# Down products of four feed-forward stages in joint form: first four output tiles between the gate chunks, the other four at the stage's end

## The chip, the cores and the metric

One core of a Trainium2 chip runs the whole program. The metric is the device time of one launch in microseconds. Three runs of the kernel before took 2083.48, 2086.43 and 2087.23 us; the median is 2086.43.

## The reference

Two blocks in a row on a 256 x 1024 activation, float32. The first block has mixers and a mixture of experts; the change does not touch it. The second has two layers, and each layer is

```
x = x + 0.5 * swiglu(rmsnorm(x, ln_ffn1[l]), w_ffn1_gu[l], w_ffn1_down[l])
x = x + mixer(rmsnorm(x, ln_mix[l]))
x = x + 0.5 * swiglu(rmsnorm(x, ln_ffn2[l]), w_ffn2_gu[l], w_ffn2_down[l])

def swiglu(h, w_gu, w_down):
    g, u = split(h @ w_gu)            # 1024 -> 2 x 2816
    return (silu(g) * u) @ w_down     # 2816 -> 1024
```

So there are four feed-forward stages. The kernel names them f10, f20, f11 and f21, and the mixers m0 and m1; they run in the order f10, m0, f20, f11, m1, f21.

## The kernel before

**Layout.** Activations lie transposed: features on the 128 partitions, the 256 tokens (T) along the free axis. x is 8 tiles of 128 features; the hidden layer is 22 tiles (2816 / 128), worked on in 11 groups of two. The residual x is updated in four quarters of two tiles; "x s q" is the event that quarter q of stage s has been added.

**Precision.** Each float32 operand is split into a high and a low part of the matmul's own format: ScalarE casts (hi, L1211), VectorE subtracts (lo, L1622). A product is three terms: w_hi x_hi + w_hi x_lo + w_lo x_hi. There are two forms of it:
- the triple (L537 to L540): three matmuls with a moving operand of 256 columns, all into one half of a PSUM bank;
- the joint form (split_products, L585): x_hi and x_lo stand side by side, one matmul of 512 columns takes w_hi with both (L594), and one of 256 takes w_lo with x_hi (L597). The two halves of a bank are added later, by whoever empties it.

Before the change the gate and up products use the joint form and the down products the triple.

**Weights.** All dense weights come in chunks of 128 x 2048 floats (1 MB), in one fixed order (dense_chunks, L89), into a ring of six slots; the sync engine's queue loads a chunk when the one six places earlier has been split (L2357). The split halves have three places (w_halves, L230): hi of a chunk waits until TensorE has used the chunk three places earlier (L1203). A stage has 11 gate chunks g, 11 up chunks u and 11 down chunks d; TensorE works in the order g0 u0 g1 u1 d0 g2 u2 d1 ... g10 u10 d9 d10. A down chunk is two hidden tiles by all eight output tiles, and banks 4 to 7 collect all eight output tiles over the whole stage, two to a bank. Gate products use banks 0 and 1, up products 2 and 3; `claim` (L524) makes TensorE wait until what a bank held has been read.

**Queues.** Every engine runs its own list in order, written out by hand. In a feed-forward stage ScalarE (ffn, L1457) does, for a group n: hi of a chunk, the copy of one half of the gate product (part, L1474), hi, silu, part of the up product, hi, the cast of the hidden tile (hid_hi, L1485). VectorE (ffn, L2085) does: lo, the join of the two halves of the gate bank (joined, L2101), its scaling by the inverse root mean square (L2106), lo, the same for up, lo, the product of the two (L2111) and its low part (L2116). In f10 VectorE also normalises x itself after group 1 (x_final, L2078): the norm that ends the first block.

**The end of a stage.** TensorE takes the last down chunk in four steps, one for each quarter of x. VectorE adds a quarter to x as its step ends (add_to_x, L1655); ScalarE multiplies x by the next stage's gain into h_hi (gained, L1219), VectorE makes h_lo (less, L1631); ScalarE then squares x for the next norm (L1248). A mixer's first products go into banks 1 and 2, and take tiles 0 to 3 of h first (L627). The feed-forward stage that follows a mixer or another feed-forward stage begins with tiles 0 to 5 of gate chunk 0 and then takes tiles 6 and 7 (split_by_rows, L600).

Of the kernel before, what the change touches and what calls it, by code (L numbers as in the profile page):

```python
# [12 lines left out]
P = 128  # L13
D = 1024
# [15 lines left out]
D_FF = 2816  # L30
GF = 2
N_GRP = D_FF // P // GF
HD = 64
N_Q, N_KV = 8, 2
N_HEADS = N_Q + N_KV
# [53 lines left out]
def dense_chunks():  # L89


    def cols(n, l, c0, w=CHUNK):
        return lambda f: of_rows(f(n, l)[:, c0:c0 + w])

    def of_rows(w):
        return w.reshape(-1, P, w.shape[1]).swapaxes(0, 1).reshape(P, -1)

    def wide(n, l, c0, half):
        return lambda f: of_rows(f(n, l)[half * D // 2:(half + 1) * D // 2, c0:c0 + 2 * CHUNK])

    def rows(n, l, g):
        return lambda f: of_rows(f(n, l)[g * GF * P:(g + 1) * GF * P])
# [15 lines left out]
    ffn_order = [("g", 0), ("u", 0), ("g", 1), ("u", 1)]  # L118
    for n in range(N_GRP):
        ffn_order += [("d", n)] + ([("g", n + 2), ("u", n + 2)] if n + 2 < N_GRP else [])  # L120
    for l in range(2):
        for s, w in ((f"f1{l}", "w_ffn1"), (f"m{l}", None), (f"f2{l}", "w_ffn2")):
            if w:
                for kind, g in ffn_order:
                    piece = rows(w + "_down_2", l, g) if kind == "d" else cols(w + "_gu_2", l, g * CHUNK + (D_FF if kind == "u" else 0))
# [40 lines left out]
def build(nc, a, out, known):  # L166
# [40 lines left out]
    def k_view(ap, n):  # L207
# [35 lines left out]
    hid_halves = [[place(f"hid_{h}{i}", GF * T, F32R, ring3_at + 4 * (2 * i + j) * GF * T)[0]  # L243
                   for j, h in enumerate(("hi", "lo"))] for i in range(2)]
# [276 lines left out]
    def pe_program(_):  # L521
# [506 lines left out]
        def ffn(s):  # L1028
# [13 lines left out]
                if g == 0 and not mean_in:  # L1042
                    square_mean(s, 7)

            def down(g):

                key, x = (s, "d", g), hid_halves[g % 2]
                w = weights(key)
                PE.wait_ge(remainder, "hid", s, g)
                last = g == N_GRP - 1  # L1050
                steps = [(f, k) for f in range(GF) for k in range(KD)]
                if last:
                    steps = [(f, k) for q in range(4) for f in range(GF) for k in (2 * q, 2 * q + 1)]
                    PE.wait_ge(remainder, key, 1)
                for n, (f, k) in enumerate(steps):
                    PE.wait_ge(remainder, key, f)
                    ins = triple(bank[4 + k // 2][:, (k % 2) * T:(k % 2 + 1) * T], [v[:, f, k, :] for v in w],
                                 [h[:, f * T:(f + 1) * T] for h in x], g == f == k % 2 == 0, False, skip_group_check=True)
                    if last and n % 4 == 3:
                        ins.then_inc(products.up(key, "q", n // 4), 1)  # L1060
                    elif not last and k == KD - 1:
                        ins.then_inc(products.up(key, f), 1)

            gate_up_of(0)
            for g in range(1, N_GRP):
                gate_up_of(g)
                if g == 1:
                    for q in range(4):
                        claim(4 + q, vec, "x", s, q)
                down(g - 1)  # L1070
            down(N_GRP - 1)

        def mix(l):
            s = f"m{l}"
# [108 lines left out]
    def used(key, f):  # L1183

        if by_rows(key) and key[1] in (0, 1) or key[0][0] == "m" and key[1] == 2:
            return key, 1
        if key[1] == "d" and key[2] == N_GRP - 1:
            return key, "q", 3
        if key[1] in ("wp", "wa"):
            return "branch", key[0], int(key[1] == "wa"), 2 * key[2] + 1  # L1190
        return key, f


    def act_program(_):
# [262 lines left out]
        def ffn(s):  # L1457
# [22 lines left out]

            def hid_hi(n):
                ACT.wait_ge(vec, "hid", s, n)
                if n >= 2:
                    ACT.wait_ge(products, (s, "d", n - 2), 1)
                S.copy(hid_halves[n % 2][0], hid_f[n % 2]).then_inc(rounded.up("hid", s, n), 1)  # L1485

            last = N_GRP - 1
            hi((s, "g", 1))
# [3 lines left out]
            if s == "f10":  # L1492
                rms_final()
            rms_later(s, 7)
            hi((s, "d", 0))
# [12 lines left out]
            if s != "f21":  # L1508
                after = STAGES[STAGES.index(s) + 1]
                if after[0] == "m":  # L1510
                    hi((after, 0))
                    hi((after, 1))
                else:
                    hi((after, "g", 0))
                for q in range(4):
                    gained(after, q)
                squares(after)

        def rms_final():
# [98 lines left out]
    def dve_program(_):  # L1618
# [466 lines left out]
        def ffn(s):  # L2085
# [22 lines left out]
            def hidden(n):  # L2108
                DVE.wait_ge(acted, "silu", s, n)
                DVE.wait_ge(vec, "up", s, n)  # L2110
                V.tensor_tensor(hid_f[n % 2], silu_f[n % 2], hid_f[n % 2], ALU.mult).then_inc(vec.up("hid", s, n), 1)  # L2111
                if n == 0:
                    lo((s, "d", 0), (0,))
                DVE.wait_ge(rounded, "hid", s, n)
                DVE.wait_ge(vec, "hid", s, n)
                V.tensor_tensor(hid_halves[n % 2][1], hid_f[n % 2], hid_halves[n % 2][0].bitcast(F32),  # L2116
                                ALU.subtract).then_inc(remainder.up("hid", s, n), 1)

            last = N_GRP - 1
            sum_squares(s)  # L2120
# [14 lines left out]
                scaled("gate", 0)  # L2135
            scaled("up", 0)
            hidden(0)
            lo((s, "d", 0), (1,))
            for n in range(1, N_GRP):
                if n > 1:  # L2140
                    lo((s, "d", n - 1))
                joined("gate", n)
                scaled("gate", n)
                lo((s, "d", n) if n == last else (s, "g", n + 1))
                joined("up", n)
                scaled("up", n)
                if n < last:
                    lo((s, "u", n + 1))
                hidden(n)
                if s == "f10" and n == 1:  # L2150
                    x_final()
            key = (s, "d", last)
            if s != "f21":
                after = STAGES[STAGES.index(s) + 1]
                lo((after, 0) if after[0] == "m" else (after, "g", 0))
            for q in range(4):
# [4 lines left out]
            if s != "f21":  # L2161
                less(after, 3)

        def head_norm(s):

# [417 lines left out]
```

## Time and profile before

| | us |
|---|---|
| median of three runs | 2086.43 |
| profiled execution | 2086.7 |
| its span | 2084.8 |
| TensorE busy | 1851.9 (89% of the span) |
| VectorE busy | 993.1 (48%) |
| ScalarE busy | 694.7 (33%) |
| mean traffic | 299 GB/s |

The span is cut into 40 equal slices; a digit is the busy share of a slice in tenths, for GB/s the number itself:

```profile
PE   9987767677998876667689999999999999999999
DVE  5622110111672111011167668876668667787665
ACT  6310000000651000000055455554446445465443
DMA  9899999999979999999975544545555554445551
```

The left half is the first block, in which DMA is full; the second block begins at about 1060 us, and there TensorE is full. Of the second block f10 takes about 1060 to 1251 us, m0 to 1384, f20 to 1574, f11 to 1760, m1 to 1893 and f21 to the end.

A matmul's record is longer than its share of the engine's time, since matmuls are pipelined: the spacing from start to start is what one costs.

### The profile page before, as it was taken

How to read it: one execution, taken by the hardware profiler on the slowest of the kernel's cores; microseconds unless marked ns; L12 is line 12 of the kernel's file. 1: busy time of each engine (PE TensorE's matmuls, PEld its weight loads, DVE VectorE, ACT ScalarE, POOL GpSimd, SP SyncE). 2: the span in 40 equal slices, each digit the busy share in tenths (PEclk: the TensorE clock that was granted, in tenths of full speed). 3: DMA queues.
4: the chain of work that ended last, by engine and by line, in shares of the span. 5: the costliest groups of instructions: out<-in, count | busy, mean ns of one | idle time of the engine just before them, and what ended most of it. 6: DMA issues, size and time to landing. Idle time of an engine off the chain costs nothing.

```text
span 2084.8 us, 32887 instructions
## 1 busy us (share of the span) xinstructions
PE 1851.9 (89%) x14626; PEld 1477.2 (71%) x14628; DVE 993.1 (48%) x1402; ACT 694.7 (33%) x1041; POOL 39.2 (2%) x46
## 2 busy tenths in 40 slices
PE   9987767677998876667689999999999999999999
PEld 7944433343894442334469999999999999999998
DVE  5622110111672111011167668876668667787665
ACT  6310000000651000000055455554446445465443
POOL 0000000000000000000000003000000000300000
PEclk9999989999999998998999999999999999999999
DMA  9899999999979999999975544545555554445551
GB/s 398 341 407 429 430 431 430 429 430 424 401 319 418 430 430 430 430 430 430 425 301 211 183 181 162 183 161 203 190 193 180 184 182 173 175 159 203 196 187 41
DMA packets 64083, 622.47 MB, mean 299 GB/s; under 512 B 7104, under 2 KB 7232, under 8 KB 14400
## 3 DMA queue, kind: packets, MB, share of 16 engines
q1 hardware_dynamic: 63936, 620.30, 73.9%
q8 instruction: 118, 1.93, 0.3%
q14 instruction: 29, 0.24, 0.0%
HBM read 619.23 MB, written 1.05 MB: 298 GB/s over the span
## 4 chain that ended last, share of the span: by engine, by line
PE 71%; DMA 19%; DVE 5%; ACT 2%; SPq 2%; issue 1%; DVEq 0%; ACTq 0%
PE ps L594 14%; PE ps L538 10%; PE ps L540 10%; PE ps L539 10%; PE ps L597 7%; PE ps L857 7%; DMA dense_ring<-in_moe_w_down 7%; DMA expert_ring_a<-in_moe_w_down 5%; PE ps L848 5%; DMA work<-in_moe_w_down 3%; PE ps L837 3%; PE ps L873 3%; DMA spare_place<-in_moe_w_down 2%; SPq L2400 2%; DMA expert_ring_b<-in_moe_w_down 2%; DVE w_lo L1622 1%
## 5 line engine op out<-in xcount | busy, mean ns | idle before, releaser
L1622 DVE TENSOR_TENSOR w_lo<-dense_ring,w_hi 128x1024 fp32r<-128x1024 f32 x390 | 460.3, 1221 | 43.8 <-ACT w_hi L1211 42.7
L1211 ACT CAST w_hi<-dense_ring 128x1024 fp32r<-128x1024 f32 x390 | 389.0, 1047 | 26.8 <-PE ps L540 26.1
L594 PE MATMUL ps<-h_both,w_hi 128*128 128x512 f32 x1344 | 337.3, 393 | 0.4 <-DVE work L2101 0.4
L594 PEld LDWEIGHTS ps<-h_both,w_hi 128*128 128x128 f32 x1344 | 241.9, 189 | 44.5 <-DVE work L2101 1.2
L1968 DVE TENSOR_TENSOR work<-work,ps 128x256 f32<-128x256 f32 x32 | 13.5, 421 | 474.5 <-ACT work L1402 474.5
L538 PE MATMUL ps<-hid_hi,w_hi 128*128 128x256 f32 x704 | 199.3, 283 | 0.6 <-DVE hid_lo L2116 0.6
L539 PE MATMUL ps<-hid_lo,w_hi 128*128 128x256 f32 x704 | 199.2, 283 | 0.0
L540 PE MATMUL ps<-hid_hi,w_lo 128*128 128x256 f32 x704 | 199.2, 283 | 0.0
L597 PEld LDWEIGHTS ps<-h_both,w_lo 128*128 128x128 f32 x1344 | 183.4, 190 | 13.1
L538 PE MATMUL ps<-h_both,w_hi 128*128 128x256 f32 x656 | 188.5, 287 | 0.4 <-DVE h_both L1628 0.3
L597 PE MATMUL ps<-h_both,w_lo 128*128 128x256 f32 x1344 | 187.4, 282 | 0.0
L540 PE MATMUL ps<-h_both,w_lo 128*128 128x256 f32 x656 | 185.6, 283 | 0.0
L539 PE MATMUL ps<-h_both,w_hi 128*128 128x256 f32 x656 | 185.6, 283 | 0.0
L1402 ACT ACTIVATE work<-ps 128x256 f32<-128x256 f32 x32 | 12.3, 383 | 475.9 <-PE ps L848 475.9
L848 PE MATMUL ps<-expert_ring_a,work 128*32 128x256 f32 x1216 | 110.8, 435 | 51.2 <-DMA expert_ring_a<-in_moe_w_up 24.4
L857 PE MATMUL ps<-dense_ring,work 128*32 128x512 f32 (+1 forms) x400 | 132.8, 595 | 22.0 <-DMA expert_ring_b<-in_moe_w_down 11.9
L2101 DVE TENSOR_TENSOR work<-ps,work 128x512 f32<-128x512 f32 x87 | 60.0, 690 | 168.1 <-ACT work L1474 168.0
L538 PEld LDWEIGHTS ps<-hid_hi,w_hi 128*128 128x128 f32 x704 | 135.2, 192 | 0.8 <-ACT work L1474 0.8
L539 PEld LDWEIGHTS ps<-hid_lo,w_hi 128*128 128x128 f32 x704 | 135.2, 192 | 0.0
L540 PEld LDWEIGHTS ps<-hid_hi,w_lo 128*128 128x128 f32 x704 | 135.2, 192 | 0.0
L538 PEld LDWEIGHTS ps<-h_both,w_hi 128*128 128x128 f32 x656 | 125.8, 192 | 1.8 <-DVE h_both L1628 0.8
L1474 ACT COPY work<-ps 128x512 f32<-128x512 f32 x87 | 50.9, 585 | 225.6 <-PE ps L597 225.6
(313 smaller groups left out, 2942.8 us busy)
## 6 DMA issues: line engine op xcount, KB each, us to landing
dense_ring<-in_dense SPq DMA_DIRECT2D x203, 1024.0 KB, 4.8
expert_ring_b<-in_moe_w_up SPq DMA_DIRECT2D x20, 2048.0 KB, 40.4
expert_ring_a<-in_moe_w_gate SPq DMA_DIRECT2D x19, 2048.0 KB, 43.0
expert_ring_a<-in_moe_w_up SPq DMA_DIRECT2D x19, 2048.0 KB, 42.3
dense_ring<-in_moe_w_down SPq DMA_DIRECT2D x17, 2048.0 KB, 34.9
dense_ring<-in_moe_w_gate SPq DMA_DIRECT2D x17, 2048.0 KB, 40.0
expert_ring_b<-in_moe_w_down SPq DMA_DIRECT2D x14, 2048.0 KB, 45.3
dense_ring<-in_moe_w_up SPq DMA_DIRECT2D x14, 2048.0 KB, 39.8
```

The costliest lines, as they stand in the source:

```text
L538: mm(o, w[0], x[0], start=start, stop=False, **kw)
L539: mm(o, w[0], x[1], start=False, stop=False, **kw)
L540: return mm(o, w[1], x[0], start=False, stop=stop, **kw)
L594: mm(bank[b + f], w[0][:, f, k, :], h_pairs[:, k, :], start=k == 0, stop=False)
L597: ins = mm(bank[b + f][:, 0:T], w[1][:, f, k, :], h_halves[0][:, k, :], start=False, stop=k == KD - 1)
L837: ins = mm(bank[b][:, (k % 4) * P:(k % 4 + 1) * P], h_tok[:, tt * D + k * P:tt * D + (k + 1) * P], pick[:, tt * P:(tt + 1) * P], start=tt ...
L848: ins = mm(bank[2 + pr][c:c + CAP, m * half:(m + 1) * half], xs[:, k, (2 * pr + x) * CAP:(2 * pr + x + 1) * CAP], w[:, k, hf * half:(hf + ...
L857: return mm(bank[b][r0:r0 + CAP, cols], hidT[pr][:, c:c + CAP], w[:, parts, f, :], start=f == 0, stop=f == FE - 1)
L873: ins = mm(bank[b][:, j * T:(j + 1) * T], y_slots[:, (2 * q + j) * P:(2 * q + j + 1) * P], spread, start=True, stop=True)
L1211: S.copy(half_of(key, f, 0), tile_of(slot(key), key, f)).then_inc(rounded.up(key, f), 1)
L1622: V.tensor_tensor(half_of(key, f, 1), tile_of(slot(key), key, f), half_of(key, f, 0).bitcast(F32), ALU.subtract).then_inc(remainder.up(key ...
L2101: V.tensor_tensor(two(to), ps[:, b:b + 2, 0:T], two(part_f[kind]), ALU.add).then_inc(vec.up("joined", s, kind, n), 1)
```

## The change

The down products take the joint form. For that the hidden tiles stand as pairs (high, low) for the whole stage (hid_pairs), 22 of them, in place of a double buffer. An output tile in the joint form needs a whole bank, and only banks 4 to 7 are free while gate and up run, so the down weights are cut in two:
- d chunks: four hidden tiles by output tiles 0 to 3. d0 to d4 come after each second group, d5 (only two hidden tiles, half a chunk) near the end.
- e chunks: eight hidden tiles by two output tiles (4 and 5 for e0 to e2, 6 and 7 for e3 to e5); e2 and e5 hold six hidden tiles. They use banks 0 to 3, after the last up product.

TensorE's order in a stage is now g0 u0 g1 u1 g2 u2 d0 g3 u3 g4 u4 d1 ... g10 u10 d4 e0 e1 d5 e2 e3 e4 e5: 34 chunks in place of 33.

The diff, cut to its core:

```diff
+LAST_OF_FFN = [("e", 0), ("e", 1), ("d", N_GRP // 2), ("e", 2), ("e", 3), ("e", 4), ("e", 5)]
...
     for n in range(N_GRP):
-        ffn_order += [("d", n)] + ([("g", n + 2), ("u", n + 2)] if n + 2 < N_GRP else [])
+        ffn_order += [("g", n), ("u", n)] + ([("d", n // 2 - 1)] if n and n % 2 == 0 else [])
+    ffn_order += LAST_OF_FFN
...
(TensorE)
-            def down(g):
...
+            def first_columns(j):
+                key = (s, "d", j)
+                w = [k_view(m, D // 2) for m in w_halves[halves_of[key]]]
+                if j == 0:
+                    for dt in range(4):
+                        claim(4 + dt, vec, "x", s, dt // 2)
+                for h in range(2 if 4 * j + 4 <= N_F else 1):
+                    fs = (2 * h, 2 * h + 1)
+                    PE.wait_ge(remainder, "hid", s, 2 * j + h)
+                    PE.wait_ge(rounded, key, h)
+                    for dt in range(4):
+                        for f in fs:
+                            mm(bank[4 + dt], w[0][:, f, dt * P:(dt + 1) * P], hid_pairs[:, 4 * j + f, :], start=j == f == 0,
+                               stop=False, skip_group_check=True)
+                    PE.wait_ge(remainder, key, h if 4 * j + 4 <= N_F else 1)
+                    for dt in range(4):
+                        for f in fs:
+                            ins = mm(bank[4 + dt][:, 0:T], w[1][:, f, dt * P:(dt + 1) * P], hid_pairs[:, 4 * j + f, 0:T],
...
+            def last_columns(i):
+                key = (s, "e", i)
+                w = weights(key)
+                c, r = divmod(i, E_ROWS)
+                ks = range(min(KD, N_F - r * KD))
+                for f in range(2):
+                    if r == 0:
+                        claim(2 * c + f, vec, "x", s, 2 + c)
+                    PE.wait_ge(rounded, key, f)
+                    for k in ks:
+                        PE.wait_ge(remainder, "hid", s, (r * KD + k) // GF)
+                        mm(bank[2 * c + f], w[0][:, f, k, :], hid_pairs[:, r * KD + k, :], start=r == k == 0, stop=False,
...
(ScalarE: the loop over the groups, and the end)
             for n in range(1, N_GRP):
-                if n > 1:
-                    hi((s, "d", n - 1))
                 part("gate", n)
-                hi((s, "d", n) if n == last else (s, "g", n + 1))
+                hi((s, "d", n // 2 - 1) if n % 2 == 0 else (s, "g", n + 1))
                 silu(n)
                 part("up", n)
-                if n < last:
+                if n % 2:
                     hi((s, "u", n + 1))
+                elif n < last:
+                    hi((s, "g", n + 1))
+                else:
+                    hi((s, "e", 0))
                 hid_hi(n)
+                if n % 2 == 0:
+                    hi((s, "u", n + 1) if n < last else (s, "e", 1))
+            after = after_of(s)
+            hi((s, "d", N_GRP // 2))
+            hi((s, "e", 2))
+            if after:
+                gained(after, 0)
+                gained(after, 1)
+            hi((s, "e", 3))
+            hi((s, "e", 4))
+            if after:
+                gained(after, 2)
+            hi((s, "e", 5))
+            if after:
+                for key in [(after, 0), (after, 1)] if after[0] == "m" else [(after, "g", 0)]:
+                    hi(key)
+                gained(after, 3)
                 squares(after)
...
(VectorE: the same order of lo in the loop; the end)
+            lo((s, "d", N_GRP // 2))
+            lo((s, "e", 2))
+            for q in range(2):
+                DVE.wait_ge(products, (s, "d", N_GRP // 2), 1)
+                add_both(s, q)
+                if after:
+                    less(after, q)
+            lo((s, "e", 3))
+            lo((s, "e", 4))
+            DVE.wait_ge(products, (s, "e", 2), 1)
+            add_both(s, 2)
+            if after:
+                less(after, 2)
+            lo((s, "e", 5))
+            if after:
                 lo((after, 0) if after[0] == "m" else (after, "g", 0))
-            for q in range(4):
-                DVE.wait_ge(products, key, "q", q)
-                add_to_x(s, q, 4 + q, 0.5)
-                if s != "f21" and q:
-                    less(after, q - 1)
-            if s != "f21":
+            for f in range(2):
+                DVE.wait_ge(products, (s, "e", 5), f)
+                add_tile(s, f)
+            if after:
                 less(after, 3)
+        def add_both(s, q):
...
+            b, x = (4, 6, 0)[q], pair(xT, q)
+            seq(V.scalar_tensor_tensor(x, ps[:, b:b + 2, 0:T], 0.5, x, ALU.mult, ALU.add))
+            V.scalar_tensor_tensor(x, ps[:, b:b + 2, T:2 * T], 0.5, x, ALU.mult, ALU.add).then_inc(vec.up("x", s, q), 1)
...
+        def add_tile(s, f):
...
+            x = xT[:, 6 + f, :]
+            seq(V.scalar_tensor_tensor(x, bank[2 + f][:, 0:T], 0.5, x, ALU.mult, ALU.add))
+            ins = V.scalar_tensor_tensor(x, bank[2 + f][:, T:2 * T], 0.5, x, ALU.mult, ALU.add)
+            ins.then_inc(vec.up("x", s, *((3,) if f else (3, "first"))), 1)
```

`seq` makes VectorE wait until the operation has ended before the next one starts. The final norm of f10 stays where it was, behind group 1's hidden tile.

## Rows read from the trace of the kernel before

**Rows 1.** Window in f10: PE, PEld, DVE, ACT, POOL busy, clock, DMA share, GB/s:

```profile
1100.00:1240.00 140.00, 140.00 (x928) 128.91 (x927) 95.40 (x107) 66.06 (x83) 0.00 (x0) 1.00 0.52 189
```

**Rows 2.** Waits of PE from 1055 us on: total us, times, longest:

```profile
PE ps L555 <- DVE work L2062: 0.7, 1, 0.7
PE ps L538 <- DVE hid_lo L2116: 0.6, 1, 0.6
PE ps L594 <- DVE work L2101: 0.4, 2, 0.2
PE ps L608 <- DVE h_both L1636: 0.2, 1, 0.2
```

**Rows 3.** Timeline of PE in f10: start us, us, line, tiles, count:

```profile
1092.65 2.00 PE L594 MATMUL ps<-h_both,w_hi 128*128 128x512 f32 x8
...
1095.44 2.00 PE L594 MATMUL ps<-h_both,w_hi 128*128 128x512 f32 x8
...
1103.82 0.28 PE L538 MATMUL ps<-hid_hi,w_hi 128*128 128x256 f32 x1
...
1109.58 2.00 PE L594 MATMUL ps<-h_both,w_hi 128*128 128x512 f32 x8
```

**Rows 4.** Timeline of PE at f20's first chunk:

```profile
1384.47 3.79 PE L608 MATMUL ps<-h_both,w_hi 128*128 128x512 f32 x16
...
1388.09 2.08 PE L612 MATMUL ps<-h_both,w_lo 128*128 128x256 f32 x16
```

**Rows 5.** Timeline of f10's start, three engines (in brackets: idle before, releaser):

```profile
1078.33 0.42 DVE L2071 TENSOR_TENSOR work<-work,ps 128x256 f32<-128x256 f32 x1
...
1085.97 2.00 ACT L1211 CAST w_hi<-dense_ring 128x1024 fp32r<-128x1024 f32 x2
...
1086.82 0.36 PE L538 MATMUL ps<-hid_hi,w_hi 128*128 128x256 f32 x1 [0.60 <-DVE hid_lo L2116]
```

**Rows 6.** Timeline of DVE in f10, from group 1's gate join:

```profile
1087.72 0.68 DVE L2101 TENSOR_TENSOR work<-ps,work 128x512 f32<-128x512 f32 x1
1088.44 0.69 DVE L2106 TENSOR_TENSOR work<-work,rinv 128x512 f32<-128x512 f32 x1
...
1094.92 0.69 DVE L2111 TENSOR_TENSOR work<-work 128x512 f32<-128x512 f32 x1
1096.30 0.69 DVE L2116 TENSOR_TENSOR hid_lo<-work,hid_hi 128x512 fp32r<-128x512 f32 x1 [0.69 <-ACT hid_hi L1485]
1096.90 1.75 DVE L2080 RECIPROCAL work<-work 128x256 f32<-128x256 f32 x1
...
1101.86 2.35 DVE L1622 TENSOR_TENSOR w_lo<-dense_ring,w_hi 128x1024 fp32r<-128x1024 f32 x2
```

**Rows 7.** Timeline at the ends of f10 and m0:

```profile
1250.81 0.40 PE L538 MATMUL ps<-w_hi,h_both 128*128 128x512 f32 x1
1251.01 0.69 DVE L1659 SCALAR_TENSOR_TENSOR xT<-ps,xT 128x512 f32<-128x512 f32 x1
...
1385.39 0.91 ACT L1230 ACTIVATE h_both<-xT,small 128x256 fp32r<-128x256 f32 x2 [4.69 <-DVE xT L1659]
1385.94 0.88 DVE L1636 SCALAR_TENSOR_TENSOR h_both<-xT,small,h_both 128x256 fp32r<-128x256 f32 x2 [0.58 <-ACT h_both L1230]
```

**Rows 8.** Timeline of PE behind waits in the first block, and one window:

```profile
402.91 5.23 PE L848 MATMUL ps<-expert_ring_a,work 128*32 128x256 f32 x64 [6.02 <-DMA expert_ring_a<-in_moe_w_up]
...
452.91 3.66 PE L848 MATMUL ps<-expert_ring_a,work 128*32 128x256 f32 x64 [0.92 <-DMA expert_ring_a<-in_moe_w_gate]
...
489.13 3.39 PE L837 MATMUL ps<-work,hT 128*128 128x128 f32 x28 [2.65 <-DVE work L1964]
494.81 1.18 PE L837 MATMUL ps<-work,hT 128*128 128x128 f32 x4 [2.28 <-issue]
...
489.13:492.50 3.37, 3.37 (x28) 3.20 (x28) 0.00 (x0) 0.59 (x1) 0.00 (x0) 1.00 1.03 435
494.81:496.00 1.19, 1.19 (x6) 1.19 (x6) 0.00 (x0) 0.00 (x0) 0.00 (x0) 0.53 0.90 386
```

More of the change, by code:

```diff
@@ L99, in wide, with first_columns, last_columns @@
         return lambda f: of_rows(f(n, l)[half * D // 2:(half + 1) * D // 2, c0:c0 + 2 * CHUNK])
-    def rows(n, l, g):
-        return lambda f: of_rows(f(n, l)[g * GF * P:(g + 1) * GF * P])
+    def first_columns(n, l, j):
+        return lambda f: of_rows(f(n, l)[j * D // 2:(j + 1) * D // 2, 0:D // 2])
+    def last_columns(n, l, i):
+        c, r = divmod(i, E_ROWS)
+        return lambda f: of_rows(f(n, l)[r * D:(r + 1) * D, D // 2 + c * CHUNK:D // 2 + (c + 1) * CHUNK])
     def heads_of(n, l):
@@ L124, in dense_chunks @@
                 for kind, g in ffn_order:
-                    piece = rows(w + "_down_2", l, g) if kind == "d" else cols(w + "_gu_2", l, g * CHUNK + (D_FF if kind == "u" else 0))
+                    if kind in "de":
+                        chunks.append(((s, kind, g), (first_columns, last_columns)[kind == "e"](w + "_down_2", l, g), True))
+                        continue
+                    piece = cols(w + "_gu_2", l, g * CHUNK + (D_FF if kind == "u" else 0))
                     chunks.append(((s, kind, g), piece, (s, kind, g) != ("f10", "g", 0)))
@@ L242, in build @@
     h_halves = [h_pairs[:, :, j * T:(j + 1) * T] for j in range(2)]
-    hid_halves = [[place(f"hid_{h}{i}", GF * T, F32R, ring3_at + 4 * (2 * i + j) * GF * T)[0]
-                   for j, h in enumerate(("hi", "lo"))] for i in range(2)]
+    hid_both, _ = place("hid_both", N_F * 2 * T, F32R, ring3_at)
+    hid_pairs = k_view(hid_both, 2 * T)
     scratch, _ = place("scratch", SCRATCH_F, F32, ring3_at + 16 * GF * T)
@@ L1043, in gate_up_of @@
                     square_mean(s, 7)
-            def down(g):
-                key, x = (s, "d", g), hid_halves[g % 2]
-                w = weights(key)
[L1049 to L1055, printed above, removed]
-                    PE.wait_ge(remainder, key, f)
[L1057 to L1062, printed above, removed]
@@ L1064, in ffn @@
-            gate_up_of(0)
-            for g in range(1, N_GRP):
-                gate_up_of(g)
-                if g == 1:
-                    for q in range(4):
-                        claim(4 + q, vec, "x", s, q)
-                down(g - 1)
-            down(N_GRP - 1)
+            def first_columns(j):
[16 more added lines that the diff above has]
+                            ins = mm(bank[4 + dt][:, 0:T], w[1][:, f, dt * P:(dt + 1) * P], hid_pairs[:, 4 * j + f, 0:T],
+                                     start=False, stop=False, skip_group_check=True)
+                    ins.then_inc(products.up(key, h if 4 * j + 4 <= N_F else 1), 1)
@@ new lines, in last_columns @@
+            def last_columns(i):
+                key = (s, "e", i)
+                w = weights(key)
+                c, r = divmod(i, E_ROWS)
+                ks = range(min(KD, N_F - r * KD))
[6 more added lines that the diff above has]
+                        mm(bank[2 * c + f], w[0][:, f, k, :], hid_pairs[:, r * KD + k, :], start=r == k == 0, stop=False,
+                           skip_group_check=True)
+                    PE.wait_ge(remainder, key, f)
+                    for k in ks:
+                        ins = mm(bank[2 * c + f][:, 0:T], w[1][:, f, k, :], hid_pairs[:, r * KD + k, 0:T], start=False, stop=False,
+                                 skip_group_check=True)
+                    ins.then_inc(products.up(key, f), 1)
@@ L1073, in mix @@
+            for g in range(N_GRP):
+                gate_up_of(g)
+                if g and g % 2 == 0:
+                    first_columns(g // 2 - 1)
+            for kind, i in LAST_OF_FFN:
+                (first_columns if kind == "d" else last_columns)(i)
         def mix(l):
@@ L1186, in used @@
             return key, 1
-        if key[1] == "d" and key[2] == N_GRP - 1:
-            return key, "q", 3
+        if key[1:] == ("d", N_GRP // 2):
+            return key, 1
         if key[1] in ("wp", "wa"):
@@ L1482, in hid_hi @@
                 ACT.wait_ge(vec, "hid", s, n)
-                if n >= 2:
-                    ACT.wait_ge(products, (s, "d", n - 2), 1)
-                S.copy(hid_halves[n % 2][0], hid_f[n % 2]).then_inc(rounded.up("hid", s, n), 1)
+                S.copy(hid_pairs[:, 2 * n:2 * n + 2, 0:T], two(hid_f[n % 2])).then_inc(rounded.up("hid", s, n), 1)
             last = N_GRP - 1
@@ L1494, in ffn @@
             rms_later(s, 7)
-            hi((s, "d", 0))
             silu(0)
@@ L2111, in hidden @@
                 V.tensor_tensor(hid_f[n % 2], silu_f[n % 2], hid_f[n % 2], ALU.mult).then_inc(vec.up("hid", s, n), 1)
[L2112 to L2113 removed]
                 DVE.wait_ge(rounded, "hid", s, n)
                 DVE.wait_ge(vec, "hid", s, n)
[L2116 to L2117 removed]
+                V.tensor_tensor(hid_pairs[:, 2 * n:2 * n + 2, T:2 * T], two(hid_f[n % 2]),
+                                hid_pairs[:, 2 * n:2 * n + 2, 0:T].bitcast(F32), ALU.subtract).then_inc(
+                                    remainder.up("hid", s, n), 1)
             last = N_GRP - 1
@@ L2148, in ffn @@
                     lo((s, "u", n + 1))
+                elif n < last:
+                    lo((s, "g", n + 1))
+                else:
+                    lo((s, "e", 0))
                 hidden(n)
+                if n % 2 == 0:
+                    lo((s, "u", n + 1) if n < last else (s, "e", 1))
                 if s == "f10" and n == 1:
                     x_final()
-            key = (s, "d", last)
-            if s != "f21":
-                after = STAGES[STAGES.index(s) + 1]
-                lo((after, 0) if after[0] == "m" else (after, "g", 0))
@@ L2156, in ffn @@
-            for q in range(4):
-                DVE.wait_ge(products, key, "q", q)
-                add_to_x(s, q, 4 + q, 0.5)
-                if s != "f21" and q:
-                    less(after, q - 1)
-            if s != "f21":
-                less(after, 3)
+            after = after_of(s)
+            lo((s, "d", N_GRP // 2))
[5 more added lines that the diff above has]
+                    less(after, q)
```

23 lines of the change are left out of this document (9 added, 14 removed).

## The prediction

> **What bounds the kernel now.** I read the stage windows first, then what TensorE waited for, then one group of the feed-forward loop, then the ends of the stages. In a window of 140 us inside f10 TensorE is busy throughout at a granted clock of 1.00, VectorE for 95.4 us, ScalarE for 66.1, and DMA holds half of its share [rows 1]; the other three stages look the same. A busy share alone would not prove a bound, since matmul ends are modelled; the waits do: of TensorE's waits from 1055 us to the end, the four rows that belong to the second block add up to 1.9 us [rows 2]. So in these stages time is the number of matmuls times their spacing, and everything that ScalarE, VectorE and DMA do is covered by them, as long as it stays ahead.
>
> **What the new product costs TensorE.** In the gate and up chunks eight 512-wide products and their eight 256-wide ones start at 1092.65 and the next eight at 1095.44; the four such blocks of a group take 1103.82 - 1092.65 = 11.17 us, 2.79 a block. The sixteen triples of a down chunk take from 1103.82 to 1109.58, 5.76 us or 0.120 us a matmul [rows 3]. Before, a stage has 11 down chunks: 11 x 5.76 = 63.4 us. The same 22 x 8 tile products in the joint form are 22 blocks: 22 x 2.79 = 61.4 us. That is 1.9 us a stage, 7.7 us over four. The trace has no joint product in the down shape; from above, a 512-wide matmul could cost what two 256-wide ones do (0.240 us; gain nearly 0), from below what those of f20's first chunk do, sixteen in 1388.09 - 1384.47 = 3.62 us, 0.226 each (gain up to 10 us over four stages) [rows 4]. I take the gate chunk's own, which has the same operands and waits.
>
> A rule of the Trainium skill says this is small even so: "TensorE: Matmul & The Clock Gate", section "Back-to-back issue gap", gives N / 2.4 + 2.5 ns for a warm matmul, so that joining two saves only one floor of 2.5 ns, and the gain over 704 joined pairs would be 1.8 us as an estimate, not 7.7; the sum would end 6 us later. The trace disagrees with the size: two 256-wide are 0.240, one 512-wide about 0.230, so some 10 ns go with each join here [rows 3].
>
> **The loop itself.** One down chunk now follows two groups. Each of the five chunks of such a period is 5.59 us of TensorE (27.9 us), and needs two casts on ScalarE (2.00 us a pair) and two subtractions on VectorE (2.35 a pair) [rows 5, 6]. VectorE also joins, scales, multiplies and splits twice: about 5 x 2.35 + 2 x 6 x 0.69 = 20 us of 27.9. I followed the in-order queues of both through a period, with all waits. The tightest place is the g chunk behind a down chunk: its cast comes after the up part, so it ends 0.2 + 0.6 (the part, an operation of the size of the adds of 0.69) + 2.0 = 2.8 us after the end of the u chunk, and TensorE has the down chunk's 5.59 us to do; the buffer that it takes was left 5.59 us earlier. The others have as much. I cost this at nothing; the cover is the chunk ahead, and without it the cost would be the 2.8 us, twice a period. The chunk count rises from 33 to 34 a stage: a 1 MB load, with DMA half idle, and 2 + 2 instructions a stage, also covered. The half-filled chunk d5 and the six-tile chunks e2 and e5 are only worked on where they hold data by TensorE: 2.79, 4.19 and 4.19 us.
>
> **Start of the first feed-forward stage (f10).** Here VectorE has the final norm as well. Two things change.
> (a) TensorE now goes from u1 straight to g2, not to d0. Before, it waited some 0.7 us, to 1086.82, for the first hidden low half. Now g2 waits for its cast, which stands on ScalarE behind the cast of the hidden tile and the gate part, as it did: it starts at 1085.97, its first half ends at 1087.0 [rows 5]. Start at about 1087.05: 0.2 us later.
> (b) g2 and u2 then end at 1087.05 + 11.17 = 1098.2, and d0 comes next; its first eight 512-wide products last to 1100.06 and then need d0's first low half. On VectorE that now stands behind the final norm and the gate join of group 2. Without the old d0 halves ahead of it the run from the gate join of group 1 (1087.72) to the multiply (1094.92), 7.2 us, starts at about 1086.35 (the hidden low half ends there, 0.69 after the hidden cast at 1085.6); multiply 1093.55, hidden low half 1.38 later at 1094.93, final norm 0.60 later at 1095.53, 4.96 us long to 1100.5, join and scale 0.72 + 0.69, first half of d0 1.2: 1103.1 [rows 6]. TensorE stands 3.0 us. If VectorE does not start earlier it is 4.4; if it catches up as much again, 1.6.
>
> **End of a stage: the wait that is added.** ScalarE's order is now: casts of d5 and e2, gain of quarter 0, gain of quarter 1, cast of e3. The gains wait for the residual add of d5's result, so everything behind them on ScalarE, e3's cast first, waits for that chain; on VectorE the subtractions of e3 and e4 stand behind the same adds, and the queue that loads chunks waits for those, but for chunks that TensorE needs some 20 us later. TensorE has only e2 (1.5 x 2.79 = 4.19 us) to cover it. From the moment TensorE leaves d5: 0.20 until VectorE starts to add (1250.81 to 1251.01); two dependent 512-wide steps, 0.72 + 0.69 (1.61); 0.03 to ScalarE, 0.55 from the gain's start to VectorE's remainder, 0.88 for the two remainders (3.07), which stand ahead of the second add; 0.72 + 0.69 (4.48); 0.03 + 0.91 for the second pair of gains (5.42); 1.0 for the first half of e3's cast (6.4), 0.05 and a cold pipeline of some 0.1 [rows 6, 7]. 6.55 - 4.19 = 2.4 us. It happens in the three stages that have a successor: 7.2 us. In f21 ScalarE has no gains, the cast goes ahead, and VectorE's subtraction of e3 (0.20 + 4 x 0.70 + 1.2 = 4.2) is in time for products that need it 1.84 us after e3's start: nothing. Bounds for each: 1.4 where adds and gains overlap by one step, 3.4 where each of the handovers costs 0.1 more. e4 and e5 follow 5.59 us apart and have time to catch up: nothing.
>
> **Into the next stage.** Before, TensorE goes on without a gap: no such wait is in [rows 2]. Now banks 2 and 3 hold tiles 6 and 7 until quarter 3 is added, and the mixer's first product claims banks 1 and 2. It waits from the end of e5: 0.20, two dependent 256-wide steps 0.45 + 0.42, 0.05 back, 0.08 cold (a first record of 0.36 behind a wait in place of 0.28): 1.2 us [rows 5, 7]. Two mixers: 2.4 us. From f20 into f11 the first chunk takes banks 0 and 1 (free by then) and works 2.7 us on tiles 0 to 5; tiles 6 and 7 come 2.2 us after e5: covered, and the 0.2 us wait of before goes [rows 2]. At the very end of f21 the last add is two steps of 256 (0.88) in place of one of 512 (0.69): 0.2 us.
>
> **Sum.** -7.7 (products) + 0.2 + 3.0 (start of f10) + 3 x 2.4 (e3) + 2 x 1.2 (mixers) - 0.2 + 0.2 = +5.1 us. The profiled execution took 2086.7 us, 0.3 above the median of 2086.43; 2086.43 + 5.1 = 2091.5 us.
>
> **Rivals.**
> 1. The clock falls behind the new gaps. Four gaps of 2.4 to 3.0 us are longer than any this part of the kernel has now. For it: behind a gap of 2.28 us, with TensorE busy for 3.39 us before it, matmuls ran at a granted clock of 0.53, about the 1.2 GHz level. Against: behind one of 2.65 us they ran at 1.00, the 2.4 GHz level. A fallen clock costs the difference of two equal runs of 64 products, behind a gap of 6.02 us and behind one of 0.92: 5.23 - 3.66 = 1.6 us each [rows 8]. All four: 5.1 + 6.3 = +11.4, 2097.8 us.
> The Trainium skill ("TensorE: Matmul & The Clock Gate", section "Why this matters for your kernels") asks for no TensorE gaps above about 3 us between bursts; by that only the gap in f10 is near, and it would add 1.6 us at most. The row at 0.53 shows that a shorter gap can do it.
> 2. The waits are short and the products fast: 512-wide matmuls in the down chunks at the spacing of f20's first chunk (gain 10 us) [rows 4], the f10 gap at 1.6, the e3 gaps at 1.4, the mixers as above: -10 + 1.8 + 4.2 + 2.4 = -1.6, 2084.8 us, no change that can be measured. For it: the chain is pieced together from single handovers, and each has slack. Against: the order on ScalarE is fixed.
> 3. Faster: ScalarE's cast of e3 does not decide. The place is e3's start in three stages: if the chain ends within the 4.19 us of e2, there is no gap, -7.2 us; and with f10's final norm done by 1100 no 3.0 either. Then -7.7 + 0.2 + 2.4 = -5.1, 2081.3 us. The point of decision is a chain of 4.2 us instead of 6.5. For it only that TensorE starves almost never now [rows 2]; against it every duration in [rows 6, 7].
>
> **How the numbers follow.** Two kernels 0.2% apart (4.2 us) can be told from each other, less cannot. Forecast (+5.1, by itself 2089 to 2094): 0.52. Rival 1, in one or more gaps: 0.20. Rival 2: 0.15. Rival 3: 0.08. Stalls that I did not see: 0.05. Of the forecast's own spread about a third lies below +4.2, so slower is 0.67 x 0.52 + 0.20 + 0.05 = 0.60; faster is most of rival 3, 0.07; within 0.2% is the rest, 0.33. Range 2085.0 to 2098.0: rival 2's centre lies at its lower edge, rival 1's at its upper.
>
> **What would show it.** In the profile after: 704 fewer matmul records, and eight 512-wide down products per 1.84 us (the first term); a TensorE wait of about 2.4 us on ScalarE's cast between e2 and e3 in three stages and none in f21; a wait of about 1.2 us on the residual add ahead of both mixers; one of about 3 us on VectorE's subtraction within the first 50 us of f10. If the e3 wait is missing, the forecast is wrong on its largest term; if behind the gaps the granted clock is below 1.00, rival 1 holds; if between these places TensorE waits in the loop, the claim that the loop stays ahead is wrong.

## The result: 0.43% slower, about 9 us

The changed kernel took 2094.11 us (median of 5 runs, 2091.65 to 2094.88) where the kernel before, on the same chip, took 2084.61 (5 runs, 2083.48 to 2087.23). The medians are 9.5 us apart; the ratio, estimated from all runs, is 1.0043, 95% interval 1.0031 to 1.0054, which is 9.0 us, 6.5 to 11.3. The two profiled executions have spans of 2092.9 and 2084.8 us, 8.1 apart. The forecast was +5.1 us; direction and range hold, the size was 3 to 4 us short.

The starts of the stages on TensorE say where the 8.1 us came from. A stretch lasts from a stage's first product to the next stage's first product, f21's to the end of the span. f10 starts at the same time in both profiles.

| stretch | start before | start after | before, us | after, us | measured | forecast |
|---|---|---|---|---|---|---|
| f10 | 1066.83 | 1066.85 | 183.98 | 190.06 | +6.1 | +4.9 |
| m0 | 1250.81 | 1256.91 | 133.66 | 133.77 | +0.1 | 0 |
| f20 | 1384.47 | 1390.68 | 187.55 | 189.54 | +2.0 | +0.5 |
| f11 | 1572.02 | 1580.22 | 187.80 | 189.34 | +1.5 | +1.5 |
| m1 | 1759.82 | 1769.56 | 133.66 | 133.75 | +0.1 | 0 |
| f21 | 1893.48 | 1903.31 | 191.32 | 189.59 | -1.7 | -1.7 |

The last column adds up those terms of the forecast that fall into a stretch. A mixer's opening wait is counted with the stage ahead of it; the 0.2 us wait of the kernel before that was to go stands behind f11's first products, so it is counted with f11:

```profile
1572.02 1.09 PE L608 MATMUL ps<-h_both,w_hi 128*128 128x512 f32 x4
1573.36 3.18 PE L608 MATMUL ps<-h_both,w_hi 128*128 128x512 f32 x12 [0.24 <-DVE h_both L1636]
```

Two stages are off, f10 by 1.2 us and f20 by 1.5; the others agree with the forecast to 0.1.

What TensorE waits for from 1060 us on, where the second block begins, in the changed kernel; columns as in [rows 2]:

```profile
PE ps L1090 <- ACT w_hi L1243: 6.2, 3, 2.1
PE ps L1074 <- DVE w_lo L1661: 2.5, 1, 2.5
PE ps L549 <- DVE xT L2230: 2.0, 2, 1.0
PE ps L605 <- ACT w_hi L1243: 1.0, 1, 1.0
PE ps L605 <- DVE work L2140: 0.8, 3, 0.4
PE ps L566 <- DVE work L2101: 0.7, 1, 0.7
```

The first three rows are the three waits that were predicted: e3's cast (three stages), d0's first low half (f10), the mixers' first products (two). The other three rows are short waits within 21 us of a stage's start, g2's cast in f10 among them; further into the loop there is none.

The product block, f10's start and f10's end on TensorE, and e3 in the two later stages that have a successor; columns as in [rows 3], in brackets the idle time and what ended it:

```profile
1087.19 2.08 PE L605 MATMUL ps<-h_both,w_hi 128*128 128x512 f32 x8 [0.95 <-ACT w_hi L1243]
...
1102.99 2.08 PE L1074 MATMUL ps<-hid_both,w_lo 128*128 128x256 f32 x8 [2.54 <-DVE w_lo L1661]
1104.86 2.51 PE L1069 MATMUL ps<-hid_both,w_hi 128*128 128x512 f32 x8
1107.21 1.12 PE L1074 MATMUL ps<-hid_both,w_lo 128*128 128x256 f32 x8
...
1130.51 2.00 PE L1069 MATMUL ps<-hid_both,w_hi 128*128 128x512 f32 x8
...
1133.30 2.00 PE L1069 MATMUL ps<-hid_both,w_hi 128*128 128x512 f32 x8
...
1233.86 1.55 PE L1090 MATMUL ps<-hid_both,w_hi 128*128 128x512 f32 x6
...
1240.28 2.08 PE L1090 MATMUL ps<-hid_both,w_hi 128*128 128x512 f32 x8 [2.06 <-ACT w_hi L1243]
1242.20 1.12 PE L1094 MATMUL ps<-hid_both,w_lo 128*128 128x256 f32 x8
...
1256.91 0.47 PE L549 MATMUL ps<-w_hi,h_both 128*128 128x512 f32 x1 [1.02 <-DVE xT L2230]
...
1563.20 3.64 PE L1090 MATMUL ps<-hid_both,w_hi 128*128 128x512 f32 x8 [2.06 <-ACT w_hi L1243]
...
1752.93 2.08 PE L1090 MATMUL ps<-hid_both,w_hi 128*128 128x512 f32 x8 [2.07 <-ACT w_hi L1243]
```

Read starts, not durations. In the loop a block is 1133.30 - 1130.51 = 2.79 us, as forecast. Behind the gap before 1102.99, eight 256-wide products take 1104.86 - 1102.99 = 1.87 us in place of 0.95, and eight 512-wide 2.35 in place of 1.84: 1.4 us lost after the wait is over. Behind the gap at 1563.20 the first eight take 3.44 in place of 1.84 (to 1566.64, where the 256-wide ones start): 1.6 us. Equal gaps at 1240.28 (1.92) and 1752.93 cost nearly nothing afterwards.

The same three places as windows; columns as in [rows 1]:

```profile
1102.99:1106.90 3.91, 3.91 (x15) 3.54 (x16) 3.88 (x5) 1.84 (x2) 0.00 (x0) 0.62 0.45 138
1240.28:1242.20 1.92, 1.92 (x8) 1.58 (x9) 1.92 (x2) 1.92 (x3) 0.00 (x0) 1.00 0.00 0
1563.20:1566.64 3.44, 3.44 (x8) 2.67 (x9) 3.44 (x4) 2.70 (x3) 0.00 (x0) 0.52 0.16 29
```

The granted clock (third number from the end) is 0.62 and 0.52 where the products are slow, so the 1.2 GHz level in most of the stretch, and 1.00, the 2.4 GHz level, where they are not.

VectorE ahead of the d0 wait, from the final norm on, answering to [rows 6]:

```profile
1095.44 1.75 DVE L2119 RECIPROCAL work<-work 128x256 f32<-128x256 f32 x1
1097.22 3.25 DVE L2121 SCALAR_TENSOR_TENSOR xT<-xT,small,work 128x256 f32<-128x256 f32 x8
1100.39 0.68 DVE L2140 TENSOR_TENSOR work<-ps,work 128x512 f32<-128x512 f32 x1
...
1101.72 2.35 DVE L1661 TENSOR_TENSOR w_lo<-dense_ring,w_hi 128x1024 fp32r<-128x1024 f32 x2
```

d0's subtraction, of which the first half releases TensorE at 1102.99, stands behind 5 us of final norm and a gate join and scale.

The chain behind the e3 wait, VectorE and ScalarE at f10's end, answering to [rows 7]:

```profile
1234.06 0.69 DVE L2221 SCALAR_TENSOR_TENSOR xT<-ps,xT 128x512 f32<-128x512 f32 x1 [6.07 <-PE ps L1074]
...
1235.51 0.91 ACT L1262 ACTIVATE h_both<-xT,small 128x256 fp32r<-128x256 f32 x2 [8.78 <-DVE xT L2222]
1236.05 0.89 DVE L1675 SCALAR_TENSOR_TENSOR h_both<-xT,small,h_both 128x256 fp32r<-128x256 f32 x2 [0.58 <-ACT h_both L1262]
1236.86 0.68 DVE L2221 SCALAR_TENSOR_TENSOR xT<-ps,xT 128x512 f32<-128x512 f32 x1
...
1238.30 0.91 ACT L1262 ACTIVATE h_both<-xT,small 128x256 fp32r<-128x256 f32 x2 [1.88 <-DVE xT L2222]
1239.11 3.88 ACT L1243 CAST w_hi<-dense_ring 128x1024 fp32r<-128x1024 f32 x4
```

ScalarE's cast, which needs nothing from the adds, starts only when the second pair of gains is issued. TensorE left d5 for e2 at 1233.86 and starts e3 at 1240.28: 6.42 us (forecast 6.55), of which e2 covers 4.19.

### The profile page after: what moved, and what is told of

It is laid out like the page before. It is cut to its first block, busy times and chain, and to the rows that moved or that the text cites. A ratio compares the mean times of both kernels' runs of the same rounds, so it can differ in the third digit from the quotient of the medians.

```text
span 2092.9 us, 31479 instructions
## 1 busy us (share of the span) xinstructions
PE 1852.3 (89%) x13922; PEld 1443.8 (69%) x13924; DVE 1014.3 (48%) x1434; ACT 703.0 (34%) x1049; POOL 39.2 (2%) x46
## 4 chain that ended last, share of the span: by engine, by line
PE 70%; DMA 19%; DVE 6%; ACT 2%; SPq 2%; issue 1%; DVEq 0%; ACTq 0%
PE ps L605 13%; PE ps L868 7%; PE ps L608 7%; DMA dense_ring<-in_moe_w_down 7%; PE ps L549 6%; PE ps L551 5%; PE ps L550 5%; DMA expert_ring_a<-in_moe_w_down 5%; PE ps L859 5%; PE ps L1069 4%; PE ps L1090 4%; DMA work<-in_moe_w_down 3%; PE ps L848 3%; PE ps L884 3%; PE ps L1074 2%; DVE w_lo L1661 2%
## 5 line engine op out<-in xcount | busy, mean ns | idle before, releaser
L1661 DVE TENSOR_TENSOR w_lo<-dense_ring,w_hi 128x1024 fp32r<-128x1024 f32 x398 | 468.3, 1222 | 42.2 <-ACT w_hi L1243 41.1
L1243 ACT CAST w_hi<-dense_ring 128x1024 fp32r<-128x1024 f32 x398 | 396.5, 1048 | 38.7 <-PE ps L551 28.1
L605 PEld LDWEIGHTS ps<-h_both,w_hi 128*128 128x128 f32 x1344 | 241.8, 189 | 46.4 <-DVE work L2140 3.1
L608 PEld LDWEIGHTS ps<-h_both,w_lo 128*128 128x128 f32 x1344 | 183.3, 190 | 13.1
L549 PEld LDWEIGHTS ps<-h_both,w_hi 128*128 128x128 f32 x656 | 125.8, 192 | 1.9 <-DVE h_both L1667 0.8
L550 PEld LDWEIGHTS ps<-h_both,w_hi 128*128 128x128 f32 x656 | 125.8, 192 | 0.2
L551 PEld LDWEIGHTS ps<-h_both,w_lo 128*128 128x128 f32 x656 | 125.8, 192 | 0.0
L859 PEld LDWEIGHTS ps<-expert_ring_a,work 128*32 128x32 f32 x1216 | 60.3, 123 | 85.9 <-issue 66.0
L868 PE MATMUL ps<-expert_ring_b,work 128*32 128x512 f32 (+1 forms) x288 | 96.6, 588 | 9.9 <-DMA expert_ring_b<-in_moe_w_down 6.8
L859 PE MATMUL ps<-dense_ring,work 128*32 128x256 f32 x992 | 100.4, 394 | 3.5 <-ACT work L1449 3.5
L859 PE MATMUL ps<-expert_ring_b,work 128*32 128x256 f32 x1088 | 86.8, 390 | 15.5 <-DMA expert_ring_a<-in_moe_w_up 6.1
```

The source lines that it names most:

```text
L549: mm(o, w[0], x[0], start=start, stop=False, **kw)
L550: mm(o, w[0], x[1], start=False, stop=False, **kw)
L551: return mm(o, w[1], x[0], start=False, stop=stop, **kw)
L605: mm(bank[b + f], w[0][:, f, k, :], h_pairs[:, k, :], start=k == 0, stop=False)
L608: ins = mm(bank[b + f][:, 0:T], w[1][:, f, k, :], h_halves[0][:, k, :], start=False, stop=k == KD - 1)
L859: ins = mm(bank[2 + pr][c:c + CAP, m * half:(m + 1) * half], xs[:, k, (2 * pr + x) * CAP:(2 * pr + x + 1) * CAP], w[:, k, hf * half:(hf + ...
```

## The experiments

The first four ran beside one set of the kernel before (median 2085.14 us), the last four beside another (2084.63); each median below is of 5 to 11 runs. "Less" compares a kernel's ratio with that of the changed kernel, 1.0043 for the first four and 1.0041 for the last. Each ratio has an interval of 2 to 3 us to either side, so such a difference is known to about 3 us. The profiles can say more: the first block, which no edit touches, ends between 1063.4 and 1066.9 us from profile to profile, and the stretches of the second block, taken as in the table above, are free of that.

**1. Only ScalarE's order at the stage's end** (in the method that lists ScalarE's work at the end of a stage):

```
             hi((s, "e", 2))
+            hi((s, "e", 3))
             if after:
                 gained(after, 0)
                 gained(after, 1)
-            hi((s, "e", 3))
```

> ScalarE casts e3 before the two gains, nothing else is changed. Theory (the cast behind the gains makes the 2.2 us wait between e2 and e3 in f10, f20 and f11, and the clock fell behind one of the three): the wait on the cast is gone from all three; TensorE does e3's first eight wide products and then waits some 0.8 us for e3's low half, which still stands on VectorE behind the adds. Against the changed kernel 3 x (2.2 - 0.8) = 4.2 us less, and 1.6 more if the clock no longer falls: about 2088 to 2090 where the changed kernel takes 2094. Rival (VectorE's adds decide, the cast only stands beside them): the wait moves to the low half at its full length, and at most 1 us is gained.

Measured 2087.69 us, ratio 1.0013 (1.0004 to 1.0022): about 6 us less, where 4.2 to 5.8 was expected; from f10's start to the end its profile is 4.8 us shorter than the changed kernel's. Its waits name what is late next, the low half of e3, which still stands behind VectorE's adds:

```profile
PE ps L1094 <- DVE w_lo L1661: 2.6, 3, 0.9
```

So the cast's place behind the gains made the e3 gap. With it the gap falls from 2.2 us to 0.9, and in f20 the clock stays up.

**2. VectorE's order as well**: in VectorE's list `lo((s, "e", 3))` goes ahead of the two adds of d5.

> Cast and low half of e3 both go ahead of the residual adds of d5's result. Theory: no wait between e2 and e3 in any stage; 3 x 2.2 us and the fallen clock in f20 (1.6) go, 8.2 us less than the changed kernel, about 2086, still with the waits at f10's start and ahead of the mixers. Rival (delaying the adds by 2.4 us moves the wait to e4, e5 or the next stage): a wait of 1 to 2 us appears there in each of the three stages, about 2090.

Measured 2084.93 us, ratio 1.0002 (0.9993 to 1.0011): 8.5 us less (8.4 in the profiles from f10's start on), no e3 wait of either kind, and no other wait in its place. The rival, that the adds come late and something behind them stalls, falls. Two moved lines give back nearly all that the change lost; the longest waits left in its profile from 1060 us on are d0's (2.5 us) and the two of the mixers (2.0 together).

**3. Only the final norm**: in f10 its reciprocal goes behind group 3, and its eight products, two at a time, behind groups 4 to 7.

```
-                if s == "f10" and n == 1:
-                    x_final()
+                if s == "f10" and n >= 3:
+                    x_final(n - 3)
...
-        def x_final():
+        def x_final(step):
+            if step == 0:
                 DVE.wait_ge(acted, "rms", "f10")
                 seq(V.reciprocal(rinv_final, root[:, 0:T]))
-            for k in range(KD):
+            for k in range(2 * step - 2, 2 * step) if 1 <= step <= 4 else ():
```

> The final norm of f10 is no longer one block of VectorE work behind group 1; the reciprocal comes behind group 3 and two of its eight products behind each of groups 4 to 7. Theory: the 2.7 us wait inside d0 of f10 goes, and with it the slow stretch behind it (8 products in 1.87 us where they take 0.95, the next 8 in 2.35 where they take 1.84): 4.1 us less than the changed kernel, about 2090. Rival (d0 is late for the join and scaling of the gate that stand ahead of its subtraction, not for the norm): the wait stays, shortened by at most 1 us; or the norm's pieces make later waits, no gain.

Measured 2090.56 us, ratio 1.0030 (1.0018 to 1.0042): 2.7 us less, where 4.1 was expected. The d0 wait is gone from its waits. TensorE at e3 in f20 and f11 in its profile:

```profile
1555.84 3.59 PE L1090 MATMUL ps<-hid_both,w_hi 128*128 128x512 f32 x8 [2.07 <-ACT w_hi L1243]
...
1745.52 2.62 PE L1090 MATMUL ps<-hid_both,w_hi 128*128 128x512 f32 x8 [2.07 <-ACT w_hi L1243]
1747.94 1.91 PE L1094 MATMUL ps<-hid_both,w_lo 128*128 128x256 f32 x8
```

Here the clock fell behind f11's gap too, where it had held in the changed kernel: 2.42 us for eight 512-wide products and more for the 256-wide behind them. The stretches of this profile settle the missing 1.4 us: f10 lasts 185.92 us, 4.1 less than in the changed kernel, as expected; f20 is the same (189.48); f11 lasts 190.90, 1.6 more. So the norm made the wait, and the fall in f11 took back part of what its move gave. That is one profile; whether the clock fell there in the other runs is not recorded.

**4. The gaps filled, nothing moved.** TensorE multiplies zeros while it waits: 12 products ahead of d0's first low half in f10, 10 ahead of e3 in the three stages. They add zero; the waits stay as long as they are.

```
+                    if (s, j, h) == ("f10", 0, 0):
+                        for _ in range(12):
+                            mm(bank[4], zeros[:, 0:P], zeros[:, :], start=False, stop=False, ...)
...
+                if (kind, i) == ("e", 3) and after_of(s):
+                    keep_awake(10, 3)
```

> The changed kernel with matmuls of zeros that add nothing in two kinds of gap: 12 inside d0 of f10, 10 ahead of e3 in the three stages (bf16, 512 wide, into a bank that is overwritten, or adding zero). The waits themselves stay. Theory (the clock falls because TensorE stands idle there): granted clock 1.00 behind all four gaps, e3 in f20 back to 1.84 us for its first eight products from 3.44, d0 in f10 without its 1.4 us: 3.0 us less, about 2091. Rival (the slow stretch has another cause, such as the DVE and DMA traffic at that time): the slow stretches stay and the time is that of the changed kernel or up to 1 us more.

Measured 2089.36 us, ratio 1.0023 (1.0014 to 1.0033): 4.2 us less, where 3.0 was expected. In its profile the d0 gap begins at 1097.00 with the zeros; windows of the gap, of d0's first products and of e3's in f20:

```profile
1097.00:1099.70 2.70, 2.70 (x13) 1.10 (x12) 2.67 (x5) 1.14 (x3) 0.00 (x0) 1.00 0.00 0
1099.72:1103.57 3.85, 3.85 (x26) 3.51 (x26) 3.81 (x5) 1.85 (x2) 0.00 (x0) 1.00 0.43 119
...
1558.43:1560.39 1.96, 1.96 (x9) 1.61 (x9) 1.96 (x2) 1.96 (x3) 0.00 (x0) 1.00 0.00 0
```

The gap is as long as before (2.7 us), and behind it the clock is 1.00. The products behind the f20 gap take 1.96 us, not 3.44. By stretches f10 is 1.2 us shorter than in the changed kernel (188.84) and f20 1.6 (187.91), the others are the same: 2.9 us in all. So the 3 us that the forecast lacked were the clock's answer to the idle engine, apart from the wait itself.

**5. Only the mixers' wait.** In the stages ahead of a mixer the last four tiles go to other banks, so that the mixer's first product claims banks whose adds come early.

```
+    def last_banks(s):
+        return ((1, 2), (0, 3)) if (after_of(s) or "-")[0] == "m" else ((0, 1), (2, 3))
...
-                        claim(2 * c + f, vec, "x", s, 2 + c)
+                        claim(last_banks(s)[c][f], vec, "x", s, 2 + c)
```

> In the two feed-forward stages ahead of a mixer the e chunks use banks 1 and 2 for tiles 4 and 5, and banks 0 and 3 for tiles 6 and 7, so that banks 1 and 2, which the mixer claims first, come free with quarter 2. Theory (the claim makes the wait ahead of the mixers): both waits of 1.2 us go, 2.4 us less than the changed kernel. Rival (the mixer then waits for something else of quarter 3, its tiles of h or the subtraction of its weights): the waits stay at 0.5 to 1.2 us under another name.

Measured 2089.55 us, ratio 1.0025 (1.0015 to 1.0035): 3.3 us less, where 2.4 was expected, and the interval holds that. By stretches f10 and f11 are 1.3 and 1.2 us shorter. The mixers' wait is gone:

```profile
PE ps L1093 <- ACT w_hi L1246: 6.0, 3, 2.1
...
PE ps L1077 <- DVE w_lo L1664: 2.6, 1, 2.6
```

**6. All three mended**: the edits of 1 and 2, 3, and 5 together.

> The three cures together: e3's cast and subtraction ahead of the adds, the final norm spread, the banks exchanged. Theory (the joint products save 7.7 us, and the new waits with the fallen clock behind them are all that stood against it): no wait over 1 us from f10's second chunk on, except the 1.0 us ahead of g2 in f10; 6 to 7 us less than the kernel before, about 0.997 of it. Rival (the time goes to the loop as well, whose queues are denser): the waits are gone, yet the time stays within 3 us of the kernel before.

Measured 2077.31 us, ratio 0.9963 (0.9949 to 0.9976): 7.3 us faster than the kernel before by the medians, 7.7 by the ratio. All of TensorE's waits in the second block, from 1060 us on:

```profile
PE ps L608 <- ACT w_hi L1246: 1.0, 1, 1.0
PE ps L608 <- DVE work L2144: 0.8, 3, 0.4
PE ps L569 <- DVE work L2104: 0.7, 1, 0.7
```

This version beats both kernels. It is the change as it would have been with its covers kept. By stretches f20 and f11 are 1.9 us shorter than in the kernel before (185.67 and 185.85), f21 1.7 and f10 1.5: 7.1 in all, which is the forecast's first term, -7.7 us, less the 0.4 us that f10 still loses at g2 and the 0.2 at f21's end.

**7. The same, with each 512-wide down product as two 256-wide ones** in the d and the e chunks, which leaves the new order and takes the joint operand away (the e chunks' lines):

```
-                        mm(..., hid_pairs[:, r * KD + k, :], ...)
+                        for h in (slice(0, T), slice(T, 2 * T)):
+                            mm(..., hid_pairs[:, r * KD + k, h], ...)
```

> As all_three, but each 512-wide matmul of a down chunk is made as two of 256, with the same weights and results; 704 pairs of them over four stages. Theory (a join saves 0.240 - 0.230 = 10 ns): 7.0 us more than all_three, within 2 us of the kernel before. Rival (a join saves only a fixed 2.5 ns): 1.8 us more than all_three.

Measured 2085.04 us, ratio 1.0004 (0.9995 to 1.0013): 7.7 us more than experiment 6. TensorE in a down chunk:

```profile
1123.20 2.08 PE L1073 MATMUL ps<-hid_both,w_hi 128*128 128x256 f32 x16
1125.12 1.12 PE L1078 MATMUL ps<-hid_both,w_lo 128*128 128x256 f32 x8
1126.08 2.08 PE L1073 MATMUL ps<-hid_both,w_hi 128*128 128x256 f32 x16
```

A block is 1126.08 - 1123.20 = 2.88 us in place of 2.79. With 704 joins in 88 blocks that is 7.7 to 7.9 us, and the times say 7.7: a join saves 11 ns. In f20 the new order without the joint operand lasts as long as the kernel before, 187.57 us against 187.55. Hence the whole gain is the joint operand; the new order of the chunks by itself gives nothing.

**8. The changed kernel once more**, to see whether the clock falls at the same places.

> The changed kernel once more, beside the others on one chip. Theory: 8 to 9 us more than the kernel before; the granted clock falls behind one to three of the four gaps of 2 to 3 us, not always the same ones. Rival: it falls behind the gaps in f10 and f20 each time, since nothing in the program differs from run to run.

Measured 2092.94 us, ratio 1.0041 (1.0028 to 1.0055). TensorE in its profile:

```profile
1101.29 2.08 PE L1074 MATMUL ps<-hid_both,w_lo 128*128 128x256 f32 x8 [2.55 <-DVE w_lo L1661]
...
1238.71 2.09 PE L1090 MATMUL ps<-hid_both,w_hi 128*128 128x512 f32 x8 [2.07 <-ACT w_hi L1243]
...
1561.61 3.47 PE L1090 MATMUL ps<-hid_both,w_hi 128*128 128x512 f32 x8 [2.07 <-ACT w_hi L1243]
...
1751.32 2.08 PE L1090 MATMUL ps<-hid_both,w_hi 128*128 128x512 f32 x8 [2.07 <-ACT w_hi L1243]
```

The same two as in the first profile: slow products follow d0's gap in f10 (256-wide ones in 1.88 us) and e3's in f20, and none follow e3's in f10 and f11. The stretches agree with the first profile's to 0.2 us. The theory's "not always the same ones" did not come out between these two profiles; the rival did.

## Why the prediction was right in kind and short in size

- **The products (-7.7): right.** 2.79 us a block, 704 fewer matmul records on the page (14626 to 13922), and experiments 6 and 7 give the term alone.
- **The loop at nothing: right.** No wait inside it in the waits after, only 0.8 us over three near stage starts (before, 0.4 over two).
- **g2 (+0.2): 1087.19 against 1086.82, so 0.4.** The 1.0 us wait for its cast is left in all variants; no run tried to remove it.
- **d0 in f10 (+3.0): 2.7.** The list of VectorE's work as I followed it gave the final norm's start at 1095.53 and the end of d0's first low half at 1103.1; the trace has 1095.44 and, for TensorE's start, 1102.99. TensorE got there 0.2 us later than I had it.
- **e3 (3 x 2.4): 3 x 2.2.** The chain took 6.42 us, not 6.55. f21 has none, as forecast, since ScalarE has no gains there.
- **The mixers (2 x 1.2): 1.2**, from 1255.73 to 1256.91. **The end of f21** came as forecast. **f20 into f11:** the 0.2 us wait is gone, but what it gave is lost at the next gate join, whose wait of 0.4 us is new.
- **The mis-sized term is the clock behind the gaps, which the sum held at zero.** It stood as rival 1, at 1.6 us a gap, with a chance of 0.20. It happened in two of the four gaps, 1.4 and 1.6 us, 3.0 in all; experiment 4 shows that it is the clock. With it the forecast's own sum is 5.1 + 3.0 = 8.1 us, and the two spans differ by 8.1. That they agree to the tenth is partly luck: the waits came out 0.9 us shorter than forecast, and small terms that the sum did not have (0.2 us each at g2, at f11's start, behind the two gaps whose clock held, and in the mixers) make up for most of it. I had set the row at 0.53 against that at 1.00 in [rows 8] and let the one undisturbed row decide. The range was right to reach to rival 1.
- Rivals 2 and 3 needed shorter chains or faster products; neither was there.

The rule of the Trainium skill that I weighed against the first term ("TensorE: Matmul & The Clock Gate", section "Back-to-back issue gap") gives a warm gap of N / 2.4 + 2.5 ns, for an isolated matmul as that section says; from it I had an estimate of 2.5 ns a join and 1.8 us. It does not fit this kernel's stream of products: experiments 6 and 7 measure 11 ns and 7.7 us. Nor does the limit in the same page of the Trainium skill, section "Why this matters for your kernels", which asks for no gaps above about 3 us, mark a safe length here: the clock fell behind gaps of 2.2 and 2.7 us.

## What to carry to other kernels

An engine that takes its instructions in order makes everything behind a new wait late: before adding one, list what stands behind it on each engine, find the item that needs nothing from the wait (here a cast and a subtraction), and move it ahead; that was worth 8.5 us of 9. Compare the chain of a wait with the length of the work that covers it, and recompute when that work is shortened, as when whole chunks become six-tile ones. A gap on a matmul engine that was busy up to it can have two prices, the wait and a spell at half speed behind it. Here the second came behind 10 of the 17 gaps of 2.2 to 2.7 us that were left open in the profiles, at 1.4 to 1.7 us each; put both in the sum.

## What the hardware showed that I had not expected

The clock's fall does not follow from the length of the gap alone. Over the profiles of the changed kernel and its variants it fell behind the 2.7 us gap of f10 in all five that have it open, behind e3's 2.2 us gap in f20 in all four that have it open, in f11 in one of four, and in f10 in none of four. TensorE shows no wait in the 100 us before each of these e3 gaps, so how long it had worked doesn't tell them apart. What does is open.

Nor does the fall always come at once. In the f20 of experiment 5:

```profile
1560.41 2.55 PE L1093 MATMUL ps<-hid_both,w_hi 128*128 128x512 f32 x8 [2.06 <-ACT w_hi L1246]
1562.75 1.91 PE L1097 MATMUL ps<-hid_both,w_lo 128*128 128x256 f32 x8
1564.46 2.38 PE L1093 MATMUL ps<-hid_both,w_hi 128*128 128x512 f32 x8
```

The granted clock is 1.00 from 1560.41 to 1561.20, when TensorE is at work again, and 0.50 from 1562.75 to 1564.46. The first eight products lose only 0.5 us and the ones behind them 1.1, and the stretch lasts as long as in the changed kernel (189.52 and 189.54). So the first products behind a gap don't show the whole price; read on to the next blocks.
